# Moving two of four weight totals in the up-projection from GpSimd to VectorE

### What is the reference?

```python
h = _modulated_norm(x, norm_ffn_g[l], shift2, scale2)
hid = _causal_dwconv(h @ w_up[l], ffn_conv_w[l], ffn_conv_b[l])
act, val = jnp.split(hid, 2, axis=-1)
x = x + gate2[:, None, :] * ((jax.nn.gelu(act) * val) @ w_down[l])
```

### What was edited?

For the up-projection's 22 block-product units POOL makes only S1 and S3. S2 and S4 are made by VectorE, each directly behind the low part (of A11, of S1) that it has to wait for. The function that made the totals of two output-projection units on VectorE is generalized for it. The down-projection's units keep all four totals on POOL.

```diff
             for pos in range(NF + PLAIN, len(SEQ) - 1):
                 if SEQ[pos][0] != "M":
-                    weight_sums(SEQ[pos])
+                    weight_sums(SEQ[pos], (0,) if SEQ[pos][0] == "U" else (0, 1))
...
-            def proj_sums(i, part):
-                n0, at = first_op["O", i], s_slots["O", i]
-                made = 4 * block_unit["O", i]
+            def block_sums(item, part):
+                n0, at = first_op[item], s_slots[item]
+                made = 4 * block_unit[item]
...
             t_low(1)
             lo(NU + 8)
+            block_sums(("U", PLAIN), 1)
             gate_mul(0)
             lo(NU + 9)
+            block_sums(("U", PLAIN), 2)
             t_low(2)
             part_low(0, "b11")
             lo(NU + 10)
+            def lo_then_sum(n, pos):
+                lo(n)
+                if SEQ[pos][0] == SEQ[pos + 1][0] == "U" and n - first_op[SEQ[pos + 1]] in (0, 1):
+                    block_sums(SEQ[pos + 1], n - first_op[SEQ[pos + 1]] + 1)
+
...
                     if soon and w == 4:
                         join(pos, 0)
-                        lo(n0 + w + 3)
+                        lo_then_sum(n0 + w + 3, pos)
                         join(pos, 1)
...
                     if late and w == 5:
-                        lo(n0 + 7)
+                        lo_then_sum(n0 + 7, pos)
                     if n0 + w + 3 < n_ops and (w or kind == "U" and u != PLAIN) and not (late and w == 4)\
                             and not (soon and w == 4):
-                        lo(n0 + w + 3)
+                        lo_then_sum(n0 + w + 3, pos)
```

More of the change, by code:

```diff
@@ L2471, in _ @@
             pair_sums(2)
-            proj_sums(0, 0)
+            block_sums(("O", 0), 0)
             lo(NB3 + 4)
-            proj_sums(0, 1)
+            block_sums(("O", 0), 1)
             lo(NB3 + 5)
-            proj_sums(0, 2)
+            block_sums(("O", 0), 2)
             mod_part(3, BANKS[(AT["B", 3] - 1) % 2][0])
@@ L2567, in first_proj @@
                 lo(n0 + 7)
-                proj_sums(1, 0)
-                proj_sums(1, 1)
+                block_sums(("O", 1), 0)
+                block_sums(("O", 1), 1)
                 lo(n0 + 8)
-                proj_sums(1, 2)
+                block_sums(("O", 1), 2)
             for i in range(3):
```

### Where does the old version spend its time?

The page is one execution under the profiler, slowest core; times in us unless marked ns, Lnnn a source line. Parts: engine busy times, 40 slices in busy tenths (PEclk is TensorE's granted clock), DMA queues, the critical chain, the costliest instruction groups (busy, mean ns, idle before and its releaser), DMA issues.

```text
span 1514.8 us, 19843 instructions
## 1 busy us (share of the span) xinstructions
PE 1497.0 (99%) x6798; PEld 1233.9 (81%) x6798; DVE 1253.2 (83%) x1596; ACT 821.4 (54%) x1237; POOL 413.1 (27%) x315
## 2 busy tenths in 40 slices
PE   7999999999999999999999999999999999999998
PEld 4888888888888888888887778888888888888887
DVE  6997888777787786798869999999999987777776
ACT  5378888734454463423436455555555553444447
POOL 0123434522222223000101333333333331333325
PEclk9999999999999999999999999999999999999999
DMA  9432233373434364572521244444444436777722
GB/s 367 169 110 61 67 91 94 117 266 118 153 126 142 109 215 146 187 232 81 173 68 31 63 167 153 154 153 153 153 153 153 153 112 233 251 250 250 250 67 112
DMA packets 212227, 231.12 MB, mean 153 GB/s; under 512 B 9920, under 2 KB 164896, under 8 KB 211360
## 3 DMA queue, kind: packets, MB, share of 16 engines
q1 hardware_dynamic: 212128, 229.86, 45.3%
HBM read 167.95 MB, written 61.87 MB: 152 GB/s over the span
## 4 chain that ended last, share of the span: by engine, by line
PE 89%; DVE 7%; ACT 1%; issue 1%; DMA 1%; POOL 1%; SPq 0%; DVEq 0%; POOLq 0%; ACTq 0%
PE ps L896 74%; PE ps L975 4%; PE ps L996 2%; PE ps L1126 1%; PE ps L1038 1%; PE ps L1261 1%; DVE wop L1961 1%; PE ps L1183 1%; DVE hidw L2673 1%; PE ps L1084 1%; DVE part_acc L2024 1%; POOL qf L770 1%; DVE hq L2616 1%; PE ps L1280 0%; DVE n L2608 0%
## 5 line engine op out<-in xcount | busy, mean ns | idle before, releaser
L1356 ACT ACTIVATE wop<-raw 128x512 fp32r<-128x512 f32 (+1 forms) x541 | 308.3, 573 | 357.5 <-PE ps L896 236.4
L1961 DVE TENSOR_TENSOR wop<-raw,wop 128x512 fp32r<-128x512 f32 (+1 forms) x541 | 372.6, 693 | 110.7 <-ACT wop L1356 109.3
L729 POOL TENSOR_TENSOR raw<-raw,raw 128x512 f32<-128x512 f32 (+1 forms) x69 | 100.5, 1456 | 857.4 <-DVE wop L1961 378.7
L896 PE MATMUL ps<-hq,wop 128*128 128x512 f32 x888 | 214.0, 390 | 1.9 <-DVE wop L1961 1.7
L896 PEld LDWEIGHTS ps<-hq,wop 128*128 128x128 f32 x888 | 166.3, 188 | 38.7 <-issue 1.6
L896 PE MATMUL ps<-dq,wop 128*128 128x512 f32 x840 | 190.6, 389 | 0.0
L896 PE MATMUL ps<-yq,wop 128*128 128x512 f32 x792 | 190.4, 389 | 0.0
L896 PEld LDWEIGHTS ps<-dq,wop 128*128 128x128 f32 x840 | 157.7, 188 | 32.7
L896 PEld LDWEIGHTS ps<-yq,wop 128*128 128x128 f32 x792 | 148.5, 188 | 31.1 <-ACT snap_p L1371 0.2
L1975 DVE TENSOR_TENSOR ps<-ps,snap_p 128x512 f32<-128x512 f32 x136 | 94.6, 695 | 38.1 <-PE ps L896 37.6
L2673 DVE SCALAR_TENSOR_TENSOR hidw<-ps,pc,hidw 128x1023 f32<-128x1023 f32 x96 | 122.5, 1277 | 0.9
(11 more groups left out here) (297 smaller groups left out, 2594.1 us busy)
## 6 DMA issues: line engine op xcount, KB each, us to landing
dq<-hid_keep SPq DMA_DIRECT2D x35, 1024.0 KB, 6.9
raw<-in_w_in SPq DMA_DIRECT2D x96, 256.0 KB, 3.9
raw<-in_w_up SPq DMA_DIRECT2D x96, 256.0 KB, 3.3
hid_keep<-part_b SPq DMA_DIRECT2D x40, 512.0 KB, 2.9
hid_keep<-part_t SPq DMA_DIRECT2D x20, 512.0 KB, 2.9
raw<-in_w_down SPq DMA_DIRECT2D x80, 128.0 KB, 2.3
ada_w<-in_w_ada SPq DMA_DIRECT2D x8, 1024.0 KB, 11.3
gate_keep<-tg SPq DMA_DIRECT2D x16, 512.0 KB, 4.2
```

Of the source, the lines that this page charges most:

```text
L729: nc.gpsimd.tensor_tensor(s1, a21, a22, ALU.add).then_inc(s_made, 1)
L896: done = nc.tensor.matmul(bank, left[:, w, lk, :], right[:, x, rk, :], start=(first and w == 0 and x == 0), stop=(last and w == 1), skip_g ...
L1356: nc.scalar.activation(wop[n % 4][:, 0, 0:depth[n], :], raw[slot][:, 0:depth[n], :], ACT.Copy).then_inc(f_hi, 1)
L1961: V.tensor_tensor(wop[n % 4][:, 1, 0:kd, :], raw[slot_of[n][0]][:, 0:kd, :], wop[n % 4][:, 0, 0:kd, :].bitcast(F32), ALU.subtract).then_in ...
```

### How fast was the old version?

| what | value |
|---|---|
| time, median of 3 runs | 1514.65 us (1514.02 to 1515.9) |
| profiled execution: its own time, its span | 1516.53 us, 1514.8 us |
| TensorE matmul (PE), busy share of the span | 1497.0 us, 99% |
| VectorE | 1253.2 us, 83% |
| ScalarE | 821.4 us, 54% |
| POOL | 413.1 us, 27% |
| chain that ended last, by engine | PE 89%, DVE 7% |

### What happened to the run time?

Change in run time: +0.21%.

The changed kernel takes 1518.49 us (median of 12 runs, 1517.07 to 1520.25) beside 1514.87 us (12 runs, 1514.02 to 1518.37): ratio 1.0021, 95% interval [1.0013, 1.0029], slower by 2.0 to 4.4 us. The profiled execution took 1518.41 us, its span is 1516.7 us.

The account below looks back on a forecast made before the run. The prediction took TensorE to bound the stage; a first-unit cost of about half a microsecond and an equal gain at the start sum to zero, within a microsecond: 1514.6 us, range 1512.8 to 1517.6.

Parts of the forecast that it names:

- TensorE bounds the stage, so that about 1 us is the most to be won: Up-projection stage: TensorE busy all 150 us from 960, one 0.8 us wait from 880 to 1300; gain about 1 us at most.
- what is added to VectorE is nearly given back: VectorE per unit: two totals of about 0.69 us added, about 0.7 us saved per POOL total gone; net 0.3 us more.
- The way in which the forecast could have ended slower, at 1523.5 us: VectorE, nearly full, falls behind; second join late in most units, 0.4 us in 22 units, 9 us; slower ending 17%.
- the second join keeps 0.9 us to spare behind the total: Second join before the seventh product: 1.67 us to spare, the total ahead of it takes about 0.75, 0.9 us stay.
- a wait for POOL's second total at the first unit costs TensorE half a microsecond, once: First unit: a VectorE total may wait for POOL's second one, costing TensorE about half a microsecond, once.
- a shorter wait for low parts at the start pays for that: Start of the stage: TensorE's 0.8 us wait for a low part may shrink by as much as the first unit's cost.

### Why was the prediction wrong?

**The main cause.** VectorE runs in order, and the change put the S2 total, which POOL made before, between a low part and the second join, the VectorE addition for which TensorE's seventh product waits. With S2 moved behind that join in every unit, all 44 totals still on VectorE, the kernel took 1515.29 us beside 1515.36 for the kernel before and 1518.15 to 1518.49 for the change. So the loss of 3.1 to 3.6 us belongs to that order; to VectorE's load belongs no part of it that can be told from zero (interval 1.4 us to either side). The traces show it at two places. At the end of unit 2, the first with a block product, TensorE's wait for the join grew from 0.99 to 2.95 us. From the seventh product of unit 4 to the down-projection the changed kernel took 387.17 us, and 387.90 in a second trace, against 386.24 before and 386.26 with S2 behind the joins.

**The step that TensorE bounds the stage, so that about 1 us is the most to be won, was right in kind.** TensorE was idle for only 2.67 us of 448 before. But the step rested on a window from 880 us, and the block products begin at 842. The part left out holds a wait of 0.91 us for a low part and, at the end of unit 2, one of 0.99 us for the very join that the change delays: the one place in the stage where TensorE waited for a join before the change. Looking at the stage from its first product would have shown it.

**The step that what is added to VectorE is nearly given back was right, and the outcome better than forecast.** The forecast was 0.3 us more per unit. From the first block product to the down-projection VectorE's busy time went from 414.59 to 415.38 us, which is 0.04 us per unit, as hidden-block work fell from 1.24 to 1.32 us an operation to 0.68 when POOL's totals were gone. The way in which the forecast could have ended slower, at 1523.5 us, was a VectorE too full to keep up in most units; it is not what happened.

The Trainium skill, SBUF — State Buffer, section "Who interferes with whom", says that a VectorE instruction with two SBUF inputs contends with a GpSimd instruction that reads SBUF, and that one with at most one SBUF input does not, outside the two-port modes. The trace agrees: the splits, both inputs in SBUF, took 1.40 us beside a POOL total and 0.68 without one; the joins, one input in PSUM, took 0.69 us in both cases.

**The step that the second join keeps 0.9 us to spare behind the total failed.** It was worked out at one late unit, where the join ended 1.67 us ahead of its product, and taken for all. At unit 2 the margin was below zero before the change, so the shift went to TensorE whole. At unit 9 the join came late through a transfer that ScalarE waited for, and VectorE for ScalarE behind it, and after the change TensorE waited there 0.33 us:

```profile
991.50 0.63 ACT L1814 ACTIVATE part_b<-hidw 128x512 fp32r<-128x512 f32 x1 [1.52 <-DMA hid_keep<-part_b]
...
992.68 1.44 DVE L1961 TENSOR_TENSOR wop<-raw,wop 128x512 fp32r<-128x512 f32 x1 [1.45 <-ACT wop L1356]
...
996.47 0.69 DVE L2455 TENSOR_TENSOR raw<-raw,raw 128x512 f32<-128x512 f32 x1
997.07 0.69 DVE L1975 TENSOR_TENSOR ps<-ps,snap_p 128x512 f32<-128x512 f32 x1
...
997.82 1.43 PE L896 MATMUL ps<-v4q,wop 128*128 128x512 f32 x5 [0.33 <-DVE ps L1975]
```

With S2 behind the join ScalarE waited there for the same kind of transfer, 1.63 us, and the join still ended 0.27 us ahead of its product:

```profile
988.11 0.63 ACT L1814 ACTIVATE part_b<-hidw 128x512 fp32r<-128x512 f32 x1 [1.63 <-DMA hid_keep<-part_b]
...
992.89 0.68 DVE L1975 TENSOR_TENSOR ps<-ps,snap_p 128x512 f32<-128x512 f32 x1
...
993.84 2.90 PE L896 MATMUL ps<-v4q,wop 128*128 128x512 f32 x12
```

**The step that a wait for POOL's second total at the first unit costs TensorE half a microsecond, once, had the right kind of wait and the wrong size.** The forecast took the block products to begin at 880 us, so its first unit was a later one. At the end of unit 2 VectorE stood 1.22 us for POOL's S3, and TensorE's wait for the join grew by 1.96 us. With only the two totals that are made there (those of unit 3) on VectorE, the kernel was 1.6 us slower (1516.95 us beside 1515.36); with these two alone back on POOL it took 1515.77 us.

**The step that a shorter wait for low parts at the start pays for that was right in kind, but the gain was too small to pay.** The two waits of 0.91 and 0.76 us became 0.28 and 0.18 in the changed kernel's trace: 1.21 us back, against 1.96 lost at the one join and 0.9 to 1.7 us behind unit 4.

**What stays open.** The traces of the changed kernel lost 1.90 and 1.84 us between the first block product and the end of the stage, the medians 3.1 to 3.6. The traced executions of the changed kernel, 1518.41 and 1518.61 us, lie near its medians; that of the kernel before, 1516.53 us, lies 1.2 to 1.7 us above its own (1514.87 to 1515.36). It reached the first block product at 842.12 us, the changed kernel at 842.36 and 842.39, and the five other kernels at 840.6 to 841.4. Most of these differences stand before anything that the change moves: one and the same product starts at 625.24 us before, at 625.51 and 625.58 in the changed kernel, and at 623.8 to 624.6 in the others. Whether the changed kernel reaches the stage later as a rule is not shown.

The mean granted clock is on record for each execution: it was 0.997 or 0.998 in 14 of 23 executions of the changed kernel, and 0.999 or 1.0 in all 53 of the kernel before that were timed beside the experiments. In the traces the clock stays at its upper level, 2.4 GHz, until after TensorE's last matmul, and is at the lower one, 1.2 GHz, in the last 0.8 to 3.7 us of the span. So no trace shows whether the lower mean costs time or only goes with a longer execution.

The shares of single units do not add up either: unit 3's order alone, taken back in the changed kernel, is worth 1.2 us, putting its totals back on POOL about 2.4, against separate medians; and single executions of one kernel lie up to 4.4 us apart. In the executions that were not traced it was not measured which later joins lose how much.

### What carries over to other kernels?

Moving work to an in-order engine is two questions: what it adds to the load, and what it is put in front of. The second is answered by the tightest places of the whole stage, here above all the end of its first unit; a margin read at one late unit, 1.67 us here, did not hold there. Where the order is free, as it was here, put the moved work behind whatever the bottleneck engine waits for, above all where the moved work itself waits for another engine.

### What did the runs show of the hardware?

Work on SBUF that POOL does beside VectorE can be nearly free for VectorE to take over: from 842 to 1290 us POOL's busy time fell by 63.55 us (139.31 to 75.76), VectorE did 41 operations more, its totals took 0.69 us each, and its busy time did not rise (417.09 to 416.54 us; 414.59 to 415.38 from the first block product to the down-projection).
